# One layer of a gated recurrent and pooling block: VectorE forms the first half's weighted inputs in one instruction, and every engine's order is laid out anew

## The edit

In the first half (n below 16) `weigh` becomes one 128x1024 instruction of VectorE, and `scan` waits for VectorE's own count; the square that reuses the root's buffer waits for that count too. In the second half the products stay with GpSimd, which now signals after each 512-token half, so that `scan` of one half waits for that half alone. In the last row block, the sum of squares is taken in halves, the product with the final gain is formed beside it, and the scaling by the reciprocal root is an instruction of its own that writes another buffer. The order of the calls is changed on all five engines; only the beginnings of these lists are shown.

```diff
             gates(0, 0)
+            gates(0, 1)
             project_x(2, 0)
-            gates(0, 1)
             project_x(2, 1)
             gates(1, 0)
             project_x(3, 0)
+            gates(1, 1)
             project_x(3, 1)
-            gates(1, 1)
-            transpose(1, 0)
-            transpose(1, 1)
             gates(2, 0)
-            transpose(1, 2)
-            transpose(1, 3)
             gates(2, 1)
-            for k in range(4, 8):
+            for k in range(0, 8):
                 transpose(1, k)
             gates(3, 0)
+            merge_u(0)
+            merge_u(1)
             project_x(4, 0)
+            merge_u(2)
+            gates(3, 1)
             project_x(4, 1)
             transpose(2, 0)
             transpose(2, 1)
@@ -469,167 +469,153 @@
             project_x(5, 1)
             for k in range(4, 8):
                 transpose(2, k)
-            for k in range(0, 4):
...
                 e.wait_ge(s["a_e"], 2 * n + 2)
                 if n >= 2:
-                    e.wait_ge(s["g_mu"], n - 1)
+                    if n < 18:
+                        e.wait_ge(s["d_mu"], n - 1)
+                    else:
+                        e.wait_ge(s["g_mu"], 2 * (n - 17))
                 i = 2 * (n % 2)
                 e.activation(out=a2[:, i:i + 2, :], in_=thr[n % 3][:], func=AF.Square).then_inc(s["a_s"], 1)
 
@@ -1065,6 +1042,19 @@
                 e.wait_ge(s["a_relu"], 32 * m + n + 1)
 
+            def square_half():
+                e.wait_ge(s["d_x2"], 31)
+                e.wait_ge(s["a_sq"], 64)
+                e.activation(out=junk2[:, 0:512], in_=x1r[3][1][:, 0:512], func=AF.Square, accum_out=stat[:, 36:37]).then_inc(s["a_sh"], 1)
+
+            def square_last():
+                e.wait_ge(s["d_x2"], 32)
+                e.activation(out=junk2[:, 512:D], in_=x1r[3][1][:, 512:D], func=AF.Square, accum_out=stat[:, 27:28]).then_inc(s["a_sq"], 1)
+                e.wait_ge(s["a_sq"], 65)
+                e.wait_ge(s["d_rc"], 4)
+                e.activation(out=stat[:, 31:32], in_=stat[:, 27:28], func=AF.Sqrt, scale=1.0 / D, bias=stat[:, 37:38]).then_inc(s["a_rt"], 1)
...
             square_ff(3, 31)
-            for k in range(0, 4):
+            for k in range(0, 3):
                 square_x2(3, k)
+            square_half()
+            square_last()
...
+            def weigh(n):
+                i = 2 * (n % 2)
+                v.wait_ge(s["a_sr"], n // 2 + 1)
+                if n < 4:
+                    v.memset(a2[:, i:i + 2, 0:1], 0.5).then_inc(s["d_fix"], 1)
+                    v.wait_ge(s["d_fix"], n + 1)
+                v.wait_ge(s["d_ti"], n + 1)
+                v.tensor_tensor(out=thi[n % 3][:], in0=thi[n % 3][:], in1=a2[:, i:i + 2, :], op=ALU.mult).then_inc(s["d_mu"], 1)
+
             def scan(n, j):
+                if n >= 16:
+                    v.wait_ge(s["g_mu"], 2 * (n - 16) + j + 1)
                 if j == 0:
-                    v.wait_ge(s["g_mu"], n + 1)
+                    if n < 16:
+                        v.wait_ge(s["d_mu"], n + 1)
...
+            def half_mean():
+                v.wait_ge(s["a_sh"], 1)
+                v.tensor_scalar(out=stat[:, 37:38], in0=stat[:, 36:37], scalar1=1.0 / D, scalar2=EPS, op0=ALU.mult, op1=ALU.add).then_inc(s["d_rc"], 1)
+
+            def norm_last():
+
+                v.wait_ge(s["d_x2"], 32)
+                v.wait_ge(q_yo[2], 48)
+                v.tensor_tensor(out=x1r[2][0][:], in0=x1r[3][1][:], in1=fgb[:], op=ALU.mult).then_inc(s["d_rc"], 1)
+                v.wait_ge(s["a_rt"], 4)
+                v.reciprocal(out=stat[:, 35:36], in_=stat[:, 31:32]).then_inc(s["d_rc"], 1)
+                v.wait_ge(s["d_rc"], 6)
+                v.tensor_scalar(out=x1r[2][0][:], in0=x1r[2][0][:], scalar1=stat[:, 35:36], scalar2=None, op0=ALU.mult).then_inc(s["d_y"], 1)
...
             taps(2, 0)
             gated_x(1)
-            norm_x(1, 2)
-            norm_x(1, 3)
             conv_end(2)
             taps(3, 2)
             taps(3, 1)
+            norm_x(1, 2)
+            norm_x(1, 3)
             taps(3, 0)
             gated_x(2)
+            conv_end(3)
+            weigh(0)
+            weigh(1)
             evict_hT(1, 4)
             evict_hT(1, 5)
-            conv_end(3)
+            scan(0, 0)
             evict_hT(1, 6)
             evict_hT(1, 7)
+            scan(0, 1)
+            scan(1, 0)
+            scan(1, 1)
             norm_x(2, 0)
+            evict_mg(1)
+            gated_x(3)
             evict_hT(2, 0)
             evict_hT(2, 1)
             taps(4, 2)
...
+            weigh(8)
+            weigh(9)
+            scan(8, 0)
+            scan(8, 1)
+            scan(9, 0)
+            scan(9, 1)
+            late_row(0)
+            gated_x(10)
+            late_row(1)
+            late_row(2)
             norm_x(6, 2)
...
             residual2(3, 3, 0)
+            half_mean()
             residual2(3, 3, 1)
-            norm_out(3, 3)
+            norm_last()
 
...
             def weigh(n):
+
                 i = 2 * (n % 2)
                 g.wait_ge(s["a_sr"], n // 2 + 1)
                 g.wait_ge(s["d_ti"], n + 1)
-                if n < 4:
-                    g.memset(a2[:, i:i + 2, 0:1], 0.5).then_inc(s["g_fix"], 1)
-                    g.wait_ge(s["g_fix"], n + 1)
-                elif n // 4 == 4:
+                if n // 4 == 4:
                     g.tensor_scalar(out=a2[:, i:i + 2, 0:1], in0=a2[:, i:i + 2, 0:1], scalar1=FM, scalar2=FN2, op0=ALU.mult, op1=ALU.add).then_inc(s["g_fix"], 1)
-                    g.wait_ge(s["g_fix"], n - 11)
+                    g.wait_ge(s["g_fix"], n - 15)
                 for j in range(2):
                     for lo in (0, 256):
                         ins = g.tensor_tensor(out=thi[n % 3][:, j, lo:lo + 256], in0=thi[n % 3][:, j, lo:lo + 256], in1=a2[:, i + j, lo:lo + 256], op=ALU.mult)
-                ins.then_inc(s["g_mu"], 1)
+                    ins.then_inc(s["g_mu"], 1)
...
             boundary(1)
+            keep_state(0)
             rstd_x(2, 0, 1)
-            weigh(0)
-            weigh(1)
-            keep_state(0)
+            keep_state(1)
             rstd_x(3, 0, 2)
-            keep_state(1)
-            weigh(2)
-            weigh(3)
-            rstd_x(3, 2, 2)
...
-                e.dma_start(out=yout[row:row + P, :], in_=x1r[m][i % 2][:]).then_inc(q_yo[i], 16)
+                e.dma_start(out=yout[row:row + P, :], in_=x1r[2][0][:] if m == 3 and i == 3 else x1r[m][i % 2][:]).then_inc(q_yo[i], 16)
...
             store_mb(0, 0)
+            store_mb(0, 1)
             load_xt(17)
             load_xt(18)
-            store_mb(0, 1)
             store_h(1)
-            for k in range(19, 23):
-                load_xt(k)
+            load_xt(19)
+            load_xt(20)
+            for k in range(3, 6):
+                load_late(k)
+            load_xt(21)
+            load_xt(22)
             store_mb(0, 2)
+            load_late(6)
             store_mb(0, 3)
             load_xt(23)
             load_xt(24)
...
```

More of the change, by code:

```diff
@@ L471, in tensor @@
                 transpose(2, k)
-            for k in range(0, 4):
-                merge_u(k)
[L474 to L484, removed]
+            merge_u(3)
+            merge_u(4)
+            project_x(6, 0)
+            gates(4, 0)
+            project_x(6, 1)
+            gates(4, 1)
+            for k in range(5, 16):
+                merge_u(k)
+            project_x(7, 0)
+            gates(5, 0)
             u_half(-1, 0, 0)
@@ L526, in tensor @@
             gate_b(0, 3)
+            project_x(9, 0)
+            gates(8, 0)
+            project_x(9, 1)
             branch_b(0, 2)
             gate_b(0, 4)
+            gates(8, 1)
             branch_b(0, 3)
             gate_b(0, 5)
-            project_x(9, 0)
+            branch_b(0, 4)
             for k in range(0, 3):
                 transpose(5, k)
[L534 to L538, removed]
+            gates(9, 0)
+            project_x(10, 0)
+            for k in range(3, 7):
                 transpose(5, k)
-            branch_b(0, 4)
+            gates(9, 1)
+            project_x(10, 1)
+            transpose(5, 7)
+            gate_b(0, 6)
             u_half(1, 0, 0)
@@ L838, in tensor @@
             mix_out(0, 3, 1)
+            mix_out(1, 0, 0)
+            branch_a(3, 0)
+            mix_out(1, 0, 1)
+            mix_out(1, 1, 0)
+            branch_a(3, 1)
+            mix_out(1, 1, 1)
+            mix_out(1, 2, 0)
+            gate_a(3, 2)
+            branch_a(3, 2)
+            for k in range(0, 8):
+                transpose2(0, k)
+            gate_a(3, 3)
+            branch_a(3, 3)
+            gate_a(3, 4)
             branch_a(3, 4)
+            gate_a(3, 5)
+            branch_a(3, 5)
             gate_a(3, 6)
-            mix_out(1, 0, 0)
-            for k in range(0, 4):
-                transpose2(0, k)
-            mix_out(1, 0, 1)
-            for k in range(4, 8):
```

(262 more changed lines are left out.)

1201 lines of the change are left out of this document (531 added, 670 removed).

## What the kernel has to compute

```python
def reference(x, c, ...):
    c_act = jax.nn.silu(c)
    mod = c_act @ w_ada + b_ada
    sh1, sc1, gt1, sh2, sc2, gt2 = jnp.split(mod, 6, axis=-1)
    h = rmsnorm(x, norm_mix_g) * (1.0 + sc1) + sh1
    x_rnn, y_rnn, u_pool, g_a, g_b = split(h @ w_in)          # 1024 columns each
    xr = causal_conv(x_rnn, conv_w, conv_b)                   # 4 taps
    hr = rg_lru(xr, w_rg_a, b_rg_a, w_rg_x, b_rg_x, a_param)
    branch_a = (gelu(y_rnn) * hr) @ w_branch_a
    branch_b = multiscale_pool(u_pool, w_pool, b_pool, pool_scale) @ w_branch_b
    x = x + gt1 * ((sigmoid(g_a) * branch_a + sigmoid(g_b) * branch_b) @ w_out)
    h = rmsnorm(x, norm_mlp_g) * (1.0 + sc2) + sh2
    x = x + gt2 * (square(relu(h @ w_up)) @ w_down)
    return rmsnorm(x, final_g)

def rg_lru(x, ...):                                           # h_t = a_t h_{t-1} + sqrt(1 - a_t^2) i_t x_t
    r = sigmoid(block_diag(x, w_a) + b_a)
    i = sigmoid(block_diag(x, w_x) + b_x)
    log_a = -8.0 * r * softplus(a_param)
    a = exp(log_a)
    mult = sqrt(-expm1(2.0 * log_a)), and 1 at the first token
    ... scan over time of (a, x * i * mult)
```

## The kernel as it stood

| | |
|---|---|
| median of the runs | 1164.63 us |
| the profiled execution's own time | 1162.87 us |
| its span, slowest core (all cores 1147.3 to 1161.3) | 1161.3 us |
| TensorE busy | 1064.3 us (92%) |
| VectorE busy | 603.4 us (52%) |
| ScalarE busy | 635.7 us (55%) |
| GpSimd busy | 245.2 us (21%) |

### Profiler output for the unedited kernel

One profiled execution on the slowest core, in us unless ns is written; L12 is line 12 of the kernel. 1 busy time (PEld: TensorE's weight loads), 2 busy tenths in 40 slices (PEclk: granted clock), 3 DMA queues, 4 the chain that ended last, 5 costly groups with the idle time before them and its releaser, 6 DMA issues.

```text
span 1161.3 us, 16568 instructions; the slowest of 8 cores (1147.3 to 1161.3 us)
## 1 busy us (share of the span) xinstructions
PE 1064.3 (92%) x5256; PEld 493.2 (42%) x5256; DVE 603.4 (52%) x916; ACT 635.7 (55%) x948; POOL 245.2 (21%) x387
## 2 busy tenths in 40 slices
PE   0468889999998997999999999999999999999997
PEld 0234344544543443444444444444444444444443
DVE  4587866587958867689777785003101200230022
ACT  3278896787867467866674335730462066007610
POOL 1224243044414455414333011000000000000000
PEclk9988999999999998999999999999999999999999
DMA  8999433179999899977966989612001100210111
GB/s 277 227 192 195 131 116 130 56 107 223 227 180 167 136 189 164 160 136 28 137 97 167 299 240 314 226 37 73 36 1 55 73 19 1 73 55 19 37 47 62
DMA packets 62740, 148.30 MB, mean 128 GB/s; under 512 B 6848, under 2 KB 22592, under 8 KB 61120
## 3 DMA queue, kind: packets, MB, share of 16 engines
q1 hardware_dynamic: 38336, 111.79, 31.7%
q0 software_dynamic: 24320, 35.46, 26.4%
HBM read 157.52 MB, written 41.95 MB: 172 GB/s over the span
## 4 chain that ended last, share of the span: by engine, by line
PE 71%; DMA 8%; issue 6%; POOL 5%; ACT 5%; DVE 3%; SPq 1%; DVEq 0%; ACTq 0%; POOLq 0%
PE ps L226 51%; PE ps L414 19%; POOL thi L2637 3%; DMA ada<-w_adaT 2%; DMA hM<-q_h 2%; DMA xt<-xin 2%; DMA q_mb<-mB 1%; DMA w_x<-w_in 1%; DVE xr L1835 1%; DMA wTb<-w_adaT 1%; ACT a L994 1%; PE ps L237 1%; PE ps L391 1%; ACT xn L943 1%; SPq L2894 1%
## 5 line engine op out<-in xcount | busy, mean ns | idle before, releaser
L226 PE MATMUL ps<-h2T,wup 128*128 128x512 bf16 x1024 | 222.2, 379 | 0.0
L414 PE MATMUL ps<-wdn,ff 128*128 128x512 bf16 x1024 | 221.7, 379 | 0.0
L1964 DVE TENSOR_TENSOR ps<-ps,gtb 128x512 f32<-128x512 f32 x32 | 22.4, 700 | 314.7 <-PE ps L414 314.7
L414 PEld LDWEIGHTS ps<-wdn,ff 128*128 128x128 bf16 x1024 | 100.2, 98 | 120.8
L226 PEld LDWEIGHTS ps<-h2T,wup 128*128 128x128 bf16 x1024 | 100.0, 98 | 120.1
L1835 DVE SCALAR_TENSOR_TENSOR xr<-ps,vecs,xr 128x511 f32<-128x511 f32 (+2 forms) x192 | 130.9, 739 | 14.3 <-ACT xr L961 14.0
L2637 POOL TENSOR_TENSOR thi<-thi,a 128x256 f32<-128x256 f32 x128 | 113.7, 918 | 93.7 <-ACT a L994 92.5
L1072 ACT ACTIVATE junk<-x1r 128x1024 bf16<-128x1024 f32 x16 | 16.9, 1058 | 206.5 <-DVE x1r L1968 206.5
L2598 POOL TENSOR_SCALAR stat<-stat 128x1 f32<-128x1 f32 (+1 forms) x47 | 11.3, 241 | 499.9 <-ACT junk L1072 314.5
L1054 ACT ACTIVATE ps<-ps 128x512 f32<-128x512 f32 x128 | 74.5, 582 | 53.5 <-PE ps L226 53.4
L1868 DVE TENSOR_TENSOR_SCAN thi<-thr,hst,thi 128x512 f32<-128x512 f32 x64 | 84.8, 1342 | 27.2 <-POOL thi L2637 27.1
(11 more groups left out here) (142 smaller groups left out, 1441.7 us busy)
## 6 DMA issues: line engine op xcount, KB each, us to landing
wTb<-w_adaT SPq DMA_DIRECT2D x32, 512.0 KB, 10.1
xt<-xin SPq DMA_DIRECT2D x29, 512.0 KB, 6.0
ada<-w_adaT SPq DMA_DIRECT2D x16, 512.0 KB, 17.1
q_up<-w_up POOLq DMA_DIRECT2D x32, 256.0 KB, 13.0
q_dn<-w_dn POOLq DMA_DIRECT2D x32, 256.0 KB, 19.9
x1b<-xin SPq DMA_DIRECT2D x16, 512.0 KB, 8.6
wup<-q_up SPq DMA_DIRECT2D x8, 1024.0 KB, 13.7
q_x<-x1b SPq DMA_DIRECT2D x16, 512.0 KB, 9.6
```

The costliest lines, as they stand in the source:

```text
L226: ins = pe.matmul(ps[b][:, lo:hi], lhsT=l, rhs=r_, start=(i == 0), stop=(i == len(pairs) - 1))
L414: ins = pe.matmul(ps[b][:, :], lhsT=ff[(32 * m + n) % NRING][:, i * P:(i + 1) * P], rhs=wdn[q][:, j, hs], start=(n == 0), stop=(n == 31))
L1964: v.tensor_tensor(out=ps[b][:, :], in0=ps[b][:, :], in1=gtb2[:, hs], op=ALU.mult).then_inc(s["d_o1"], 1)
```

## Timing with the edit

The edit cost 0.8% of the run time.

The changed kernel took 1176.56 us (median; lowest 1170.33) against 1164.63 us: a ratio of 1.008, 95% interval 1.0049 to 1.0111. The forecast was 1151 us.

The account below looks back on a forecast made before the run. TensorE, busy 1064 of 1161 us, was taken as the bound. Gains of 7, 5 and 3 us, less 2 us for VectorE's added work, plus 1 us of tail gave 14 us: from 1164.6 to about 1151 us, range 1137 to 1167.

Parts of the forecast that it names:

- The step that failed: Whole kernel: TensorE, busy 1064 of 1161 us, sets the time; only its idle time and lowered-clock stretches can be won.
- The way that was named to the other side: VectorE's in-order 19.5 us hold back conv results TensorE needs; if all showed, near 1184 us; no chance of its own given.
- The 14 us of gain: Whole kernel: the forecast's summed gain, from 1164.6 to about 1151 us.
- A third of the 21.8 us of idle time from 60 to 210 us: First half, TensorE idle time: about 7 us back as the link from ScalarE's root to VectorE's scan shortens.
- 5 of the 14.1 us from 360 to 480 us, and 3 of the clock: 5 us of TensorE's idle time there, and 3 of roughly 16 us that two 0.93-clock stretches cost.
- the way that was forecast: Late rows' loads move to an earlier, emptier time of the DMA queues (share 0.64 against 1.01).
- The tail: Kernel's end: half the 1.06 us square and about 0.5 us of the 1.28 us last instruction leave, 1 us.
- VectorE's product: First half: one VectorE instruction of 1.22 us replaces four GpSimd pieces of 0.72 us median each.
- less 2 us for VectorE's added work: Deduction from the gain for 16 x 1.22 = 19.5 us charged to VectorE between 90 and 370 us.

## Review

### Why the prediction was wrong, and what of it held

**The main cause of the measured 1176.56 us is TensorE's clock: on pairs of cores (0 and 1, 2 and 3 and so on) it was granted at 0.81 of full speed from 147 to 308 us.** In the profiled execution the four cores with that stretch end at 1170.1 us in the mean ((1172.0 + 1175.3 + 1166.2 + 1166.9) / 4), the four without it at 1146.2, so it costs 23.9 us. Over 150 to 306 us one core with it ran 753 matmuls and one without it 882, at 154 and 150 us of busy time. The time of the kernel is that of its slowest core, so one such pair is enough. In two other sets of executions, on other chips, the same kernel had no such stretch and took 1152.0 and 1153.5 us, ratios 0.9898 and 0.9896 to the kernel before: the forecast was 1151.

**The step that failed** is the first one: that only the idle time and the low-clock stretches of the kernel before could change, so that 210 to 360 us, at clock 1.00 before, would stay at 1.00. There the slowest core was granted 0.87 in the mean and ran 724 matmuls instead of 802. The sum had no term for a clock that falls where TensorE is busy, and the range (1137 to 1167 us) none either. The way that was named to the other side, VectorE's added 19.5 us holding back TensorE, is not what set the time: on a core that kept its clock, TensorE's longest waits for VectorE after 60 us are 3.8 us, at 135 us, and 3.3 us, after 360 us, and the four cores that kept it end 11 us earlier than the median core before.

**What brings the stretch on is settled only in part.** It belongs to the changed kernel more than to chance: in the two sets in which it came, every execution of the changed kernel had it (in the second of them on 12 of 20 pairs of cores, while the kernel before had such clocks on 5 of 36 beside it), and in the profiled execution of each it began at 145 to 148 us. VectorE's products alone do not bring it: with these in the old order, none of 24 pairs had it on the chip of that second set. Nor is the changed kernel enough by itself: in the two other sets, on two other chips, none of 32 pairs had it. Chip and moment changed together there, so which of them decides is open.

That leaves the new order, alone or together with the products on VectorE: the new order without them ran only on a chip on which the changed kernel has no stretch. In the new order TensorE stands still for 3.8 us at 135 us, falls to half clock and goes from there into dense matmuls. All eight cores did so in both profiled executions, and only ten of these sixteen got the stretch, so the standstill and the fall are not enough. Those that got it were five pairs whose two cores came back to clock 1.00 within 2.5 us of each other, each core's time counted from its own start; in the three pairs that did not, the cores were 3.5 to 6 us apart. That was seen afterwards and not tested, and on the chips without the stretch six of eight pairs came back within 2.25 us and had none. Whether the standstill or the load after it is to blame stays open: filling it, and putting one like it into the kernel before, were tried only on chips on which the changed kernel has no stretch. There, a standstill with the fall to half clock did not bring the stretch in the profiled executions, and with the filled one two cores once ended as cores with it do.

**The 14 us of gain were right in size and partly in the wrong place.** Without the stretch, 13.2 and 12.1 us came (1152.0 against 1165.2 and 1153.5 against 1165.6 us). That the total is so close is partly luck, since its largest part failed and others came out larger; on core 1, which ended 14.1 us earlier (1143.4 against 1157.5), TensorE has 7.8 us less idle time and, its clock lowered for less of the time, 6.3 us less busy time. Of the parts of the sum:
- "A third of the 21.8 us of idle time from 60 to 210 us": nothing came. A core that kept its clock was idle there for 23.4 us, 22.0 before; the new order brought the standstill of 3.8 us with it. Before 60 us, where no change was forecast, core 1 has 2.3 us less idle time.
- "5 of the 14.1 us from 360 to 480 us, and 3 of the clock": on core 1, 5.9 us of idle time went from 360 to 480 us, and the clock rose from 0.94 to 0.99, worth an estimated 5 us (0.05 x 108.2 us of busy time). The waits for ScalarE's tanh (5.0 us) and for the second half's input tile (3.0 us) are gone. The DMA share there fell from 0.99 to 0.86, the way that was forecast.
- The tail: 0.8 us instead of 1.
- VectorE's product: 1.224 us, as forecast.

**The two parts of the change gained only together, and the prediction priced them apart.** The products on VectorE in the old order cost 1% (1172.44 us against 1162.45): VectorE works its list off in order and comes late to the rows that TensorE waits for, 7.7 us in one place. The new order with the products left on GpSimd also costs 1% (1176.39 against 1165.21): the scans wait 37.7 us for them in the first half. Each holds for the one place in the list at which the products were put; other places were not tried. Together, on cores that keep their clock, they gain 1%. A term "less 2 us for VectorE's added work" is therefore not a property of the product, but of the list that it is put into.

### What to carry to other kernels

Before explaining a slower time by the change, look at every core's span and granted clock: two groups of cores, 24 us apart, with the clock at 0.81 in one long stretch, say that a part of the time is not the schedule's, and the cores without it say what the schedule is worth. A time from one set of executions is then not the last word: the same kernel was 1% slower than the kernel before in two sets and 1% faster in two others, on other chips. And when work moves to an engine that runs in order, price it together with the order that it is put into: each of the two parts of this change alone, as it was placed here, cost 1%.

### What the runs showed of the hardware that was not expected

- A third level of TensorE's clock, 0.81, came on two cores of a pair together: on pairs 2 and 3, and 6 and 7, in one profiled execution, on 0 and 1, 2 and 3, and 6 and 7 in the other. It began at 144.75 to 147.5 us, after the clock had come back from 0.50 to 1.00 at 138.5 to 142.75 us, lasted 160 to 162 us and ended while TensorE went on as busy as before. The Trainium skill ("TensorE: Matmul & The Clock Gate", Part 1) tells of a peak-current limit that takes a whole die (cores 0 to 3, or 4 to 7) to 13/16 of the clock and holds it as long as the load lasts. The level agrees with the trace (0.81); that it takes the whole die and lasts with the load does not: in three of the four dies that the two traces show with it, only two of the four cores had it, and it ended under load, at clock 1.00 from 310 us on. Whether it is that limit, no run here shows.
- In the changed kernel GpSimd's 28 copies of the state, 128x2 each, take 1.022 us in the median, 0.198 before. With the products on VectorE in the old order they take 0.192, and with the new order and the products on GpSimd 0.194, so the long copies come only with both parts together. In the changed kernel one copy took 1.01 us, at 92.90 us, beside a scan on VectorE, and one 0.19 us, at 95.74 us, when VectorE stood idle; whether the scans beside them make them long was not tried.
